# A decoder block on one core: scratch moved out of two load slots, the last output block turned by token tile, one head's two score maps in two PSUM banks, and filler products while experts are chosen

## The chip, the cores and the metric

The kernel runs on one NeuronCore of a Trainium2 chip. A NeuronCore has a matrix engine (TensorE; PE in the profile, PEld for its weight loads), a vector engine (VectorE, DVE), a scalar engine (ScalarE, ACT), GpSimd (POOL), and a queue engine (SyncE, SP) that here only issues transfers. Each engine runs its own list of instructions in order and waits on semaphores. Working memory is SBUF (128 partitions); TensorE writes to PSUM, eight banks of 512 float32 columns per partition. The metric is the device time of one launch in microseconds (us); lower is better.

## The reference

256 tokens of width 2048, float32, one layer:

```python
h = rms_norm(x, g_mix)
proj = h @ w_in                       # 2048 x 6144: dq dk dv sq sk sv, 8 heads each
a = softmax(q1 k1) - lam * softmax(q2 k2)     # differential attention, head size 64, causal
y_diff = rms_norm(a @ dv) @ w_br_diff         # 1024 x 2048
y_sb = stick_breaking(sq, sk, sv) @ w_br_sb   # 1024 x 2048
gates = sigmoid(h @ w_gate)                   # 2048 x 4096
x = x + (gates[0] * y_diff + gates[1] * y_sb) @ w_out
hn = rms_norm(x, g_moe)
group = argmax(softmax(hn @ w_group + b_group))         # 1 of 4 groups
top2 = top_k(hn @ w_router + b_router, within group)    # 2 of 8 experts
x = x + sum over the two experts of weight * (silu(hn @ w_up_gate) * (hn @ w_up)) @ w_down
return rms_norm(x, g_final)                   # 32 experts, each 3 x 2048 x 512
```

The weights are read once. The 32 experts alone are 32 x 3 x 2048 x 512 x 4 bytes = 402.7 MB.

## The kernel before, in words

Everything is written out by hand: each engine's list stands in one block of code, and semaphores tie the lists together. There is no planner; the order of work is the order of the code on each engine and of the transfers on SP's one queue.

**Load slots.** Weights come in slots of 2 MB. Four slots are `ring`; in the expert stage four more lie in memory that earlier stages used: two in `qkv` (slots 4 and 5, elements 4096 to 12287 of `qkv_flat`) and two in `gates` (slots 6 and 7). A slot is filled again when TensorE has counted it free (`slots_used`).

**Dense stages.** The input projection, the gate projection, the branch projections and the output projection multiply 2 x 2 blocks with seven products in place of eight. Products `p1` to `p7` go to fixed banks (`p5` bank 0, `p7` bank 1, `p6` bank 2, `p4` bank 3, `p1` bank 4, `p2` bank 5, `p3` bank 6); VectorE makes the sums of weights (`mix`: `t3`, `t2`, `t1`, `t4`) ahead of them and adds the banks up behind them. The branch and output projections are units u = 0 to 5: 0 to 3 are the branches, 4 and 5 (`LAST`) the two column halves of `w_out`. The sums need scratch: `out_w1`, `out_w2` for weights, `out_s1` to `out_s4` for tokens, most of it in the `qkv` memory that later is slots 4 and 5.

**Attention inside the gate projection.** TensorE goes through 14 gate products per head (7 products of 2 chunks) and puts one small piece of attention (`attend`) behind some of them: `q1`, `q2` (transposes), `d0`, `d1` (the two score maps of the differential head: 64-row products), `z` (stick-breaking scores), `t`, `o`, `s`, `bh`. All pieces write bank 7, and each waits until the one before it has been read (`part_read`).

**Last block and routing.** When the second half of the output projection is done, VectorE adds its banks into `x_tok` in the order tile 1, tile 0 of the third column block (`x_added` 7 and 8), ScalarE squares them for the norm, TensorE turns the block into `x2T` by way of ScalarE (`turn_x2`, `copy_x2`) and finishes the routing logits (`route_block`). VectorE makes the norm, then the logits, the best group, the two best experts (`chosen_b`); TensorE counts ranks with small products (L931, L934); VectorE makes `rank` (L1814 to L1818) and, per group of four experts, the 0/1 matrices that pick tokens (L1833, L1837). GpSimd copies `x_tok` into `x_rows`, 8 copies, for the gather.

**Experts.** 8 groups of 4 experts (`experts`), at most 32 tokens each. Per group TensorE gathers tokens with `pick_norm` (L980), VectorE copies them to `xgT` with the norm's weight (L1846), and the products run in four 32-column strips of the array at once (L1001, L1022; down projection L1040). For the first group the loads are halves of two experts (`fill_first`), and a slot is free again early, after 16 products (L1004). After the first eight slots SP waits for these releases (`load_experts`).

```python
def fill_first(n):                    # L458: loads 0..7 go to slots 4, 5, 6, 7, 0, 1, 2, 3
    s = (n + RING) % MOE_RING
```

## Time and profile before

| | |
|---|---|
| median of 3 runs | 1696.38 us (1695.3 to 1697.07) |
| profiled execution | 1695.28 us, span of its instructions 1693.5 us |
| TensorE busy | 1291.8 us (76%) |
| VectorE, ScalarE, GpSimd busy | 583.7, 221.8, 59.7 us |
| transfers | 526.48 MB, mean 311 GB/s |

The span runs from the first to the last instruction; 1.8 us of the launch lie outside it. A busy share is a mean over the whole span: up to about 750 us the kernel is in its dense stages, behind them in the routing and the experts, and these two halves have different limits.
### The profile page before, as it was taken

To read this page: it belongs to the slowest core of one execution; us is meant where nothing else is said; L and a number is where in the kernel's file an instruction comes from. 1 tells how busy PE (TensorE), PEld (TensorE's weight loads), DVE (VectorE), ACT (ScalarE), POOL (GpSimd) and SP (SyncE) were. 2 spreads that over 40 slices of the span, in tenths; PEclk is the share of its full clock that TensorE was granted. 3 is DMA by queue.
4 is the path that set the end of the run, shared out by engine and by line. 5 is a ranking of instruction groups with operands and counts; after the bars stand their busy time and mean duration, and the time that the engine had idled before them with its cause. 6 is when DMAs were issued, how large, how long until landed. Compare 5 with 4: busy or idle time off the path is not lost.

```text
span 1693.5 us, 15824 instructions
## 1 busy us (share of the span) xinstructions
PE 1291.8 (76%) x5806; PEld 556.5 (33%) x5806; DVE 583.7 (34%) x930; ACT 221.8 (13%) x466; POOL 59.7 (4%) x108
## 2 busy tenths in 40 slices
PE   8999999999999999987475584564664744855745
PEld 4444444445455444443131131131221311311311
DVE  6655445576677876740020020010200200200203
ACT  2000000333233200120010010010100100100101
POOL 0012000001010000110000000000000000000000
PEclk9999999999999999989787797787887877977868
DMA  8555451533444647469999999999999999999996
GB/s 305 196 158 197 156 190 62 218 119 148 149 149 142 206 151 256 139 283 390 429 428 427 427 428 430 428 428 428 428 429 428 429 428 429 429 428 429 427 428 254
DMA packets 63709, 526.48 MB, mean 311 GB/s; under 512 B 5536, under 2 KB 5872, under 8 KB 37680
## 3 DMA queue, kind: packets, MB, share of 16 engines
q1 hardware_dynamic: 62656, 524.31, 76.5%
q0 software_dynamic: 416, 1.38, 0.4%
q8 instruction: 27, 0.44, 0.1%
q10 hardware_dynamic: 592, 0.21, 0.1%
q14 instruction: 18, 0.15, 0.0%
HBM read 523.77 MB, written 2.10 MB: 311 GB/s over the span
## 4 chain that ended last, share of the span: by engine, by line
PE 56%; DMA 38%; SPq 2%; DVE 1%; issue 1%; DVEq 1%; ACT 0%; ACTq 0%
DMA ring<-in_w_up_gate 25%; PE bank L720 14%; DMA ring<-in_w_down 13%; PE bank L818 12%; PE bank L861 11%; PE bank L1022 8%; PE bank L1040 4%; PE bank L694 2%; SPq L456 1%; PE bank L1001 1%; PE bank L761 1%; PE bank L980 1%; DMA x_tok<-in_x 1%; PE bank L971 0%; PE bank L681 0%
## 5 line engine op out<-in xcount | busy, mean ns | idle before, releaser
L1022 PE MATMUL bank<-ring,hT 128*32 128x512 f32 x960 | 135.1, 726 | 109.9 <-DMA ring<-in_w_up_gate 109.9
L1022 PE MATMUL bank<-qkv,hT 128*32 128x512 f32 x480 | 122.7, 669 | 87.2 <-DMA gates<-in_w_up 81.7
L1851 DVE TENSOR_TENSOR small_mem<-small_mem,bank 128x512 f32<-128x512 f32 x8 | 5.5, 688 | 409.0 <-ACT small_mem L1245 409.0
L1040 PE MATMUL bank<-qkv,small_mem 128*32 128x512 f32 x256 | 73.5, 739 | 65.3 <-DMA gates<-in_w_down 65.3
L1022 PE MATMUL bank<-gates,hT 128*32 128x512 f32 x480 | 122.6, 670 | 0.0
L1040 PE MATMUL bank<-ring,small_mem 128*32 128x512 f32 x448 | 64.9, 745 | 71.6 <-DMA ring<-in_w_down 71.6
L818 PE MATMUL bank<-ring,hT 128*128 128x512 f32 x256 | 118.6, 596 | 0.0
L1022 PEld LDWEIGHTS bank<-ring,hT 128*32 128x32 f32 x960 | 34.4, 130 | 205.5 <-issue 115.6
L861 PE MATMUL bank<-ring,qkv 128*128 128x512 f32 x224 | 100.8, 592 | 0.4 <-DVE ring L1593 0.4
L1855 DVE COPY hT<-bank 128x512 f32<-128x512 f32 x14 | 9.0, 686 | 266.1 <-PE bank L1040 266.1
L1022 PEld LDWEIGHTS bank<-qkv,hT 128*32 128x32 f32 x480 | 34.1, 121 | 163.1 <-issue 162.3
L980 PE MATMUL bank<-mask_upto,qkv 128*128 128x128 f32 x512 | 64.7, 287 | 19.1 <-DVEq L1838 19.1
L720 PE MATMUL bank<-gates,small_mem 128*128 128x512 f32 x160 | 75.3, 593 | 0.0
L720 PE MATMUL bank<-ring,small_mem 128*128 128x512 f32 x160 | 75.2, 592 | 0.0
L1040 PE MATMUL bank<-gates,small_mem 128*32 128x512 f32 x256 | 73.5, 739 | 0.0
L980 PEld LDWEIGHTS bank<-mask_upto,qkv 128*128 128x128 f32 x512 | 61.6, 200 | 32.4 <-issue 26.7
L720 PE MATMUL bank<-ring,gates 128*128 128x512 f32 x160 | 71.9, 592 | 0.0
L1846 DVE TENSOR_TENSOR hT<-bank,g_moe_rows 128x256 f32<-128x256 f32 x64 | 27.2, 425 | 105.6 <-PE bank L980 105.6
L971 PE MATMUL bank<-hT,small_mem 128*128 128x512 f32 x128 | 57.6, 600 | 6.3 <-DVE hT L1855 6.3
L818 PEld LDWEIGHTS bank<-ring,hT 128*128 128x128 f32 x256 | 46.2, 190 | 45.6 <-issue 45.2
L818 PE MATMUL bank<-ring 128*128 128x512 f32 x128 | 61.0, 599 | 0.0
L1342 DVE TENSOR_TENSOR gates<-ring 128x1024 f32<-128x1024 f32 x23 | 28.5, 1237 | 89.5 <-PE bank L720 82.5
(303 smaller groups left out, 1594.4 us busy)
## 6 DMA issues: line engine op xcount, KB each, us to landing
ring<-in_w_up_gate SPq DMA_DIRECT2D x62, 2048.0 KB, 21.6
qkv<-in_w_up SPq DMA_DIRECT2D x32, 2048.0 KB, 15.2
gates<-in_w_up SPq DMA_DIRECT2D x30, 2048.0 KB, 24.0
ring<-in_w_down SPq DMA_DIRECT2D x30, 2048.0 KB, 20.1
ring<-in_w_in SPq DMA_DIRECT2D x48, 1024.0 KB, 7.1
ring<-in_w_gate SPq DMA_DIRECT2D x32, 1024.0 KB, 7.3
qkv<-in_w_down SPq DMA_DIRECT2D x16, 2048.0 KB, 17.3
gates<-in_w_down SPq DMA_DIRECT2D x16, 2048.0 KB, 26.1
```

Of the source, the lines that this page charges most:

```text
L456: sp.dma_start(slots[s], src).then_inc(slot_full[s][0], 16)
L694: mm = pe.matmul(bank[n][:], a[:, 2 * c + k], b[:, k], start=(c == 1 and k == 0), stop=(c == CHUNKS - 1 and k == 1))
L720: mm = pe.matmul(bank[n][:], a[:, 2 * c + k], b[:, k], start=(c == 0 and k == 0), stop=(c == CHUNKS - 1 and k == 1))
L761: mm = pe.matmul(bank[7][:, c], qkT[r, 0, t * P:(t + 1) * P], qkT[r, 1, 0:(t + 1) * P], start=True, stop=True)
L818: mm = pe.matmul(bank[product_bank[p]][:], a[:, 2 * c + k], b[:, k], start=(c == 0 and k == 0), stop=(c == CHUNKS - 1 and k == 1))
L861: mm = pe.matmul(bank[4 if (u, p) == (LAST, "p2") else product_bank[p]][:], a[:, 2 * c + k], b[:, k], start=(c == 0 and k == 0), stop=(c = ...
L971: pe.matmul(bank[(2 + n) % 4][:], placeT[:, t * P:(t + 1) * P], y_sb[:, b * BLK:(b + 1) * BLK], start=True, stop=True).then_inc(combined, 1)
L980: mm = pe.matmul(bank[(2, 3, 6, 7)[q % 4]][:, k * P:(k + 1) * P], x_rows[:, t, 2 * q + k], pick_norm[:, t], start=(t == 0), stop=(t == TT ...
L1022: mm = pe.matmul(bank[w][c, :], xgT[:, k, c], weights[j][:, kk], start=(k == 0), stop=(k == KD - 1), tile_position=(0, j * SLOTS))
L1040: mm = pe.matmul(bank[4 + b][c, :], actT[:, f, c], weights[j][:, f % 2 * OUT_BLOCKS + b], start=(f == 0), stop=(f == FF // P - 1), tile_po ...
L1342: dve.tensor_tensor(w1, quarter(c, 0, 1), quarter(c, 0, 0), ALU.subtract).then_inc(weights_mixed, 1)
L1846: dve.tensor_tensor(xgT[:, 2 * q:2 * q + 2], bank[(2, 3, 6, 7)[q % 4]][:, 0:2 * P].rearrange("p (k s) -> p k s", k=2), g_moe_rows[:, 2 * q ...
```

## The change

What it does, by engine:

- **SP.** Scratch is moved so that slots 4 and 5 are unused from the end of the branches on; their first expert loads (`fill_first(0)`, `(1)`) are issued at the end of unit 3, ahead of the second half of `w_out`, in place of at the end of unit 5. The scratch of the output units now lies in elements 0 to 4095 of `qkv_flat` (where `x_rows` comes later), at the end of `small_mem`, and in `mixT` itself.
- **POOL.** Since `x_rows` shares memory with that scratch, its first copy waits for the last `p5` and the last weight sum of unit 5.
- **Scores.** In even heads `d0` and `d1` are one piece: four products, the two maps alternating, map 0 (partitions 0 to 63) into bank 7, map 1 (partitions 64 to 127) into bank 3. Bank 3 is that of `p4`; the piece waits for the reads of the previous `p4` sums, and the next first `p4` waits for VectorE's read of the map (`spare_read`).
- **Last block.** Its transposes go by token tile, tile 1 first. VectorE scales tile 1, ScalarE tile 0; logits follow tile by tile.
- **Routing.** TensorE multiplies `ident` by a part of `w_route` into bank 4, which nobody reads: five products behind the logits, one behind the ranks. The weights of the two experts (`weigh`) are made behind the first group's picks, `slot_id` starts at 2T so that `rank` needs no subtraction, and VectorE's first group stands outside the loop. TensorE's first product waits for each pair of `xgT` blocks only.

```diff
-        out_s1, out_s2, out_s4 = (part(qkv_flat, (8 + n) * KH * P, KH, P) for n in range(3))
-        out_s3 = part(qkv_flat, 7 * KH * P, KH, P)
-        out_w1, out_w2 = (part(qkv_flat, (5 + n) * KH * P, 2, BLK) for n in range(2))
+        br_w1, br_w2 = (part(qkv_flat, (5 + n) * KH * P, 2, BLK) for n in range(2))
+        out_w1, out_w2 = (part(qkv_flat, n * KH * P, 2, BLK) for n in range(2))
+        out_s1, out_s2 = (part(qkv_flat, (2 + n) * KH * P, KH, P) for n in range(2))
+        out_s3 = part(small_mem, 4 * KH * P, KH, P)
+        out_s4 = mixT[:, 0:KH, P:T]
...
                 if n == RING:
+                    sp.wait_ge(*done_when[3, "p3", 1])
+                    fill_first(0)
+                    fill_first(1)
                     sp.wait_ge(mix_turned, 2 * OUT_BLOCKS)
                     fill_first(2)
                     fill_first(3)
...
-            sp.wait_ge(*done_when[LAST, "p3", CHUNKS - 1])
-            sp.wait_ge(out_mixed, len(mixes))
-            fill_first(0)
-            fill_first(1)
...
-            pool.iota(slot_id[:], [[1, SLOTS]], base=0, channel_multiplier=0,
+            pool.iota(slot_id[:], [[1, SLOTS]], base=2 * T, channel_multiplier=0,
...
+                if n == 0:
+                    pool.wait_ge(*done_when[LAST, "p5", CHUNKS - 1])
+                    pool.wait_ge(out_mixed, len(mixes))
                 pool.wait_ge(x_added, OUT_BLOCKS if n < OUT_BLOCKS else n + 1)
...
-                if kind in ("d0", "d1"):
+                if kind == "d0" and head % 2 == 0:
+                    if head:
+                        pe.wait_ge(gate_read, 6 * (head // 2 - 1) + gate_reads["p4"])
+                    else:
+                        pe.wait_ge(product_added, 7 * (TURN_GATE - 1) + in_reads["p4"])
+                    for t in range(TT):
+                        for m in range(2):
+                            r, c = slice(m * HQ, (m + 1) * HQ), slice(t * P, (2 * t + 1) * P)
+                            mm = pe.matmul(bank[(7, 3)[m]][:, c], qkT[r, 0, t * P:(t + 1) * P],
+                                           qkT[r, 1, 0:(t + 1) * P], start=True, stop=True)
+                elif kind in ("d0", "d1"):
...
+                    elif p == "p4":
+                        pe.wait_ge(spare_read, g + 1)
...
-            pe.wait_ge(x_added, 2 * OUT_BLOCKS)
-            for h in range(2):
-                turn_x2(2, h, x2_banks[3][h])
-            route_block(3, 2).then_inc(logits_made, 1)
-
+            for t in (1, 0):
+                pe.wait_ge(x_added, 2 * OUT_BLOCKS - t)
+                for k in range(4):
+                    mm = pe.transpose(bank[x2_banks[3][t]][:, k * P:(k + 1) * P],
+                                      x_cols[:, t, 2, k * P:(k + 1) * P], ident[:])
+                mm.then_inc(turned, 1)
+            for t in (1, 0):
+                if t:
+                    pe.wait_ge(x2_scaled, 1)
+                for k in range(4):
+                    if t == 0:
+                        pe.wait_ge(turned_act, 4 * (OUT_BLOCKS - 1) + k + 1)
+                    mm = pe.matmul(bank[(7, 5)[t]][:, 0:NG + NE], x2T[1][:, k, t * P:(t + 1) * P],
+                                   w_route[:, 8 + k], start=False, stop=(k == 3))
+            mm.then_inc(logits_made, 1)
+
+            def keep_busy(n):
+
+                for _ in range(n):
+                    pe.matmul(bank[4][:], ident[:], w_route_flat[:, 0:BLK], start=True, stop=True)
+
+            keep_busy(5)
             pe.wait_ge(chosen_made, 1)
...
             mm.then_inc(ranks_made, 1)
+            keep_busy(1)
...
-                    if w:
-                        pe.wait_ge(xg_made, 2 * (half + 1))
-                    else:
+                    if not w:
...
+                        if w and kk % 2 == 0:
+                            pe.wait_ge(xg_made, k // 2 + 1)
...
-                    dve.wait_ge(part_made, part_no[("d0", "d1")[m], head])
-                    dve.scalar_tensor_tensor(out=prob[:, m], in0=bank[7][:, 0:3 * P], scalar=HQ ** -0.5,
...
+                    own = m and head % 2 == 0
+                    dve.wait_ge(part_made, part_no["d0" if own else ("d0", "d1")[m], head])
+                    dve.scalar_tensor_tensor(out=prob[:, m], in0=bank[3 if own else 7][:, 0:3 * P],
...
+            dve.wait_ge(turned, 2 * OUT_BLOCKS - 1)
+            dve.tensor_tensor(x2T[1][:, :, P:T], bank[x2_banks[3][1]][:].rearrange("p (k s) -> p k s", k=4),
+                              g_moe_sb[:, 8:12].unsqueeze(2).broadcast_to([P, 4, P]), ALU.mult).then_inc(x2_scaled, 1)
             dve.wait_ge(squared, 2)
...
+                if first:
+                    weigh()
...
-            with dve.Fori(0, GROUPS - 1) as g:
+            experts(0, 0, first=True)
+            with dve.Fori(1, GROUPS - 1) as g:
```

On TensorE, in an even head behind the fourth gate product (bank 0 is `p5`), before (L818 is a gate product, L761 a score product, L764 the piece `z`):

```order
L818 MATMUL bank0<-ring 128x512
L761 MATMUL bank7<-small_mem 128x128 [waits part_read]
L761 MATMUL bank7<-small_mem 128x256
L818 MATMUL bank5<-ring,hT 128x512 [waits slot_full0_1,slot_full0_0,gate_read]
L818 MATMUL bank5<-ring,hT 128x512
L761 MATMUL bank7<-small_mem 128x128 [waits part_read]
L761 MATMUL bank7<-small_mem 128x256
L818 MATMUL bank6<-ring 128x512 [waits slot_full0_1,slot_full0_0,gate_read]
```

The same place in the changed kernel, where L835 is a gate product and L770 a score product:

```order
L835 MATMUL bank0<-ring 128x512
L770 MATMUL bank7<-small_mem 128x128 [waits gate_read,part_read]
L770 MATMUL bank3<-small_mem 128x128
L770 MATMUL bank7<-small_mem 128x256
L770 MATMUL bank3<-small_mem 128x256
L835 MATMUL bank5<-ring,hT 128x512 [waits slot_full0_1,slot_full0_0,gate_read]
L835 MATMUL bank5<-ring,hT 128x512
L835 MATMUL bank6<-ring 128x512 [waits slot_full0_1,slot_full0_0,gate_read]
```

The second pair of score products has moved up beside the first, with the two banks alternating, and one return from score to gate products is gone.

On VectorE, from `weigh` to the first copy of gathered tokens, before (L1807 and L1810 `weigh`, L1814 to L1818 `rank` and its subtraction, L1865 the entry of the loop over groups, L1833 and L1837 the picks):

```order
L1807 SCALAR_TENSOR_TENSOR small_mem<-small_mem 128x2 [waits route_exped]
L1810 RECIPROCAL small_mem<-small_mem 128x2
L1814 SCALAR_TENSOR_TENSOR small_mem<-bank1,small_mem 128x64 [waits ranks_made]
L1816 TENSOR_REDUCE small_mem<-bank1 128x1
L1818 TENSOR_SCALAR small_mem<-small_mem 128x64
L1865 UNCONDITIONAL_BRANCH
L1824 REGISTER_ALU
L1833 ISA [waits place_turned]
L1833 TENSOR_TENSOR small_mem<-slot_id,small_mem 128x128
L1833 ISA
L1833 TENSOR_TENSOR small_mem<-slot_id,small_mem 128x128
L1837 TENSOR_SCALAR mask_upto<-small_mem,rstd 128x128 x2
```

The same stretch in the changed kernel (L1851 and L1853 `rank`, L1877 and L1881 the picks, L1859 and L1862 `weigh`, L1892 the copies):

```order
L1847 TENSOR_TENSOR small_mem<-small_mem 128x64
L1851 SCALAR_TENSOR_TENSOR small_mem<-bank1,small_mem 128x64 [waits ranks_made]
L1853 TENSOR_REDUCE small_mem<-bank1 128x1
L1877 TENSOR_TENSOR small_mem<-slot_id,small_mem 128x128 [waits place_turned]
L1877 TENSOR_TENSOR small_mem<-slot_id,small_mem 128x128
L1881 TENSOR_SCALAR mask_upto<-small_mem,rstd 128x128 x2
L1859 SCALAR_TENSOR_TENSOR small_mem<-small_mem 128x2 [waits route_exped]
L1862 RECIPROCAL small_mem<-small_mem 128x2
L1892 TENSOR_TENSOR hT<-bank2,g_moe_rows 128x256 [waits gathered]
```

`weigh` has moved from ahead of the ranks to behind the picks, and the subtraction, the branch into the loop and its register work no longer lie between `rank` and the picks.

On TensorE, from the last logits to the gather, before (L655 the logits, L931 and L934 the ranks, L980 the gather):

```order
L655 MATMUL bank5<-w_route,small_mem 128x36
L931 MATMUL bank1<-chosen_b,before_b 128x32 [waits chosen_made]
L931 MATMUL bank1<-chosen_b,ones_b 128x32
L931 MATMUL bank1<-chosen_b,before_b 128x32
L934 MATMUL bank1<-chosen_b,ones_b 128x32 x2
L980 MATMUL bank2<-mask_upto,qkv 128x128 [waits rows_made,added,picks_made]
```

The same stretch in the changed kernel (L953 the logits, L960 the filler, L966 and L969 the ranks, L1016 the gather):

```order
L953 MATMUL bank7<-w_route,small_mem 128x36 [waits turned_act] x4
L960 MATMUL bank4<-w_route,ident 128x512 x5
L966 MATMUL bank1<-chosen_b,before_b 128x32 [waits chosen_made]
L966 MATMUL bank1<-chosen_b,ones_b 128x32
L966 MATMUL bank1<-chosen_b,before_b 128x32
L969 MATMUL bank1<-chosen_b,ones_b 128x32 x2
L960 MATMUL bank4<-w_route,ident 128x512
L1016 MATMUL bank2<-mask_upto,qkv 128x128 [waits rows_made,added,picks_made]
```

Six filler products of 512 columns now stand in the two gaps in which TensorE waited for VectorE.

## Rows read from the trace of the kernel before

**Rows 1.** The page: its first line, and the line of GB/s in 40 slices.

```profile
span 1693.5 us, 15824 instructions
...
GB/s 305 196 158 197 156 190 62 218 119 148 149 149 142 206 151 256 139 283 390 429 428 427 427 428 430 428 428 428 428 429 428 429 428 429 429 428 429 427 428 254
```

**Rows 2.** SP's timeline, 725 to 770 us: start, length, issues, idle before.

```profile
732.19 0.88 SPq L461 DMA_DIRECT2D qkv<-in_w_up  x2
...
743.37 5.59 SPq L461 DMA_DIRECT2D ring<-in_w_up_gate  x2
768.15 0.82 SPq L456 DMA_DIRECT2D qkv<-in_w_up  x2
```

**Rows 3.** Stretches of 1 us: busy time by engine, then PEclk, DMA share, GB/s.

```profile
753.00:754.00 1.00, 0.01 (x1) 0.00 (x0) 0.73 (x5) 0.01 (x1) 0.57 (x1) 0.67 1.05 434
...
763.00:764.00 1.00, 0.89 (x5) 0.70 (x4) 0.07 (x1) 0.00 (x0) 0.38 (x2) 0.71 0.96 401
...
766.00:767.00 1.00, 1.00 (x12) 0.26 (x8) 0.00 (x0) 0.00 (x0) 0.57 (x3) 1.00 0.10 41
```

**Rows 4.** TensorE's timeline, 368 to 378 us: an even head (head 2).

```profile
368.11 1.88 PE L818 MATMUL bank<-gates,ring 128*128 128x512 f32 x4
369.83 1.88 PE L818 MATMUL bank<-ring 128*128 128x512 f32 x4
371.64 0.92 PE L761 MATMUL bank<-small_mem 64*128 64x128 f32 x4
...
377.07 0.38 PE L764 MATMUL bank<-small_mem 128*128 128x128 f32 x2
```

**Rows 5.** Timeline of all engines, 698 to 707 us.

```profile
698.61 7.03 POOL L609 COPY qkv<-x_tok 128x512 f32<-128x512 f32 x4 [164.79 <-DVE x_tok L1701]
698.64 2.11 DVE L1606 TENSOR_TENSOR ring<-qkv,ring 128x1024 f32<-128x1024 f32 x1
...
702.88 1.95 PE L861 MATMUL bank<-ring,qkv 128*128 128x512 f32 x4 [0.42 <-DVE ring L1593]
...
706.65 1.21 DVE L1606 TENSOR_TENSOR ring<-qkv,ring 128x1024 f32<-128x1024 f32 x1
```

**Rows 6.** Timeline of all engines, 731 to 741 us.

```profile
735.59 4.22 DVE L1701 TENSOR_TENSOR x_tok<-x_tok,small_mem 128x512 f32<-128x512 f32 x4
...
738.87 1.04 PE L645 MATMUL bank<-ident,x_tok 128*128 128x128 f32 x8
```

**Rows 7.** Timeline of all engines, 748 to 770 us.

```profile
748.60 0.69 DVE L1701 TENSOR_TENSOR x_tok<-x_tok,bank 128x512 f32<-128x512 f32 x1 [1.03 <-PE bank L861]
...
749.34 0.85 PEld L645 LDWEIGHTS bank<-ident,x_tok 128*128 128x128 f32 x8 [1.61 <-DVE x_tok L1701]
...
750.16 0.16 DVE L1303 TENSOR_REDUCE sums<-ssq 128x2 f32<-128x8 f32 x1 [0.88 <-ACTq L1197]
...
751.04 1.98 PE L655 MATMUL bank<-w_route,small_mem 128*128 128x36 f32 x16 [0.61 <-ACT small_mem L1205]
...
753.25 0.42 DVE L1773 SCALAR_TENSOR_TENSOR small_mem<-bank,rstd,b_route 128x36 f32<-128x36 f32 x2
...
757.31 0.21 PE L934 MATMUL bank<-chosen_b,ones_b 128*128 128x32 bf16 x2
...
758.02 0.23 DVE L1814 SCALAR_TENSOR_TENSOR small_mem<-bank,small_mem 128x64 f32<-128x64 f32 x1
...
758.16 0.18 DVE L1816 TENSOR_REDUCE small_mem<-bank 128x1 f32<-128x32 f32 x1
...
759.14 0.49 DVE L1833 TENSOR_TENSOR small_mem<-slot_id,small_mem 128x128 f32<-128x128 f32 x2 [0.49 <-issue]
...
760.28 3.60 PE L980 MATMUL bank<-mask_upto,qkv 128*128 128x128 f32 x16 [2.76 <-DVEq L1838]
...
764.41 3.64 PE L1001 MATMUL bank<-qkv,hT 128*32 128x512 f32 x32 [0.52 <-DVE hT L1846]
...
767.98 2.05 PE L980 MATMUL bank<-mask_upto,qkv 128*128 128x128 f32 x16
```

More of the change, by code:

```diff
@@ L374, in decoder_block @@
             for n in range(per_head):
-                if n in head_parts:
+                if n in head_parts and (head_parts[n], head % 2) != ("d1", 0):
                     parts.append((head_parts[n], head))
@@ L1229, in _ @@
             act.sem_inc(squared, 1)
-            copy_x2(3, 2)
+            act.wait_ge(turned, 2 * OUT_BLOCKS)
+            for k in range(4):
+                act.activation(x2T[1][:, k, 0:P], bank[x2_banks[3][0]][:, k * P:(k + 1) * P], ACT.Copy,
+                               scale=g_moe_sb[:, 8 + k:9 + k]).then_inc(turned_act, 1)
             act.wait_ge(route_shifted, 1)
@@ L1791, in _ @@
             dve.drain()
+            dve.tensor_tensor(shifted[:, :, 0:NG], logits[:, :, 0:NG], bc(best[:, :, 0:1], NG),
+                              ALU.subtract).then_inc(route_shifted, 1)
             for t in range(TT):
```

43 lines of the change are left out of this document (22 added, 21 removed).

## The prediction, made before the changed kernel was run

> **What bounds the kernel now.** I read the page first, then stretches of time around the change of stage, then SP's timeline, then the engines' timelines between these points. The line of GB/s shows two regimes [rows 1]: in the first 18 slices of 42.3 us the transfers run far below their best, and from the 20th to the last but one they stand at 427 to 430 GB/s without a dip. The expert stage is a single stream. Its 402.7 MB at 428 GB/s take 941 us, more than half of the span, and nothing that an engine does inside that stage can move the end unless it starves the stream. So the question is when the stream can run without a break.
>
> It does not do so from its first byte. Eight slots (16.8 MB) are filled ahead; a ninth load needs a free slot. SP issues the last of the eight at about 749 us (743.37 plus 5.59) and the ninth only at 768.15 [rows 2]; in between the transfers run dry, as the stretch 766 to 767 us shows with a DMA share of 0.10 [rows 3]. What frees the slot is TensorE's first expert product, 764.41 plus 3.64 = 768.05 us [rows 7]. From there 385.9 MB are left, 902 us at 428 GB/s, to about 1670 us, and the rest up to 1693.5 is the tail behind the last load. So **each microsecond by which that first release comes earlier is a microsecond of the kernel**, as long as the eight fills have landed by then. The release stands at the end of one chain: the dense stages on TensorE, the last additions, the norm, the routing, the picks, the gather, sixteen products.
>
> In the gate stage TensorE has no idle time at all: its instructions follow each other, 1.72 us per gate product (368.11 to 369.83) [rows 4]. There a piece of work taken from TensorE shortens the chain by its whole length.
>
> **The early fills.** Slots 4 and 5 are loaded at the end of the branches in place of at 732.19 [rows 2]. By itself this is worth nothing: it is the same eight slots, and the release waits for the routing. But in the kernel before the fills end near 766 us [rows 3], so a release more than about 2 us earlier would only put loads behind a queue that is still busy. With 4.2 MB fewer behind 732 us (9.8 us at 428 GB/s) the fills end near 757. The move removes a limit; I count it 0. Its cost is 4.2 MB more in the queue between units 3 and 4. `w_out`'s second half stands behind it, but the two slices there (635 to 720 us) moved 256 and 139 GB/s [rows 1], and 4.2 MB more are 100 GB/s over one slice: 0 too.
>
> **Scores.** Between the product that starts at 369.83 and `z` at 377.07 lie three gate products and two score pieces: 7.24 - 3 x 1.72 = 2.08 us for both [rows 4]. A gate product is four instructions of 512 columns in 1.72 us, so the 768 columns of one piece (128 and 256, two instructions each) are 0.64 us of work by that price. Two pieces are 1.29 us of work, and the rest, 0.8 us, is paid for going from 128-row to 64-row products and back: 0.4 per piece. The change goes there once per even head in place of twice: -0.4. Whether the two maps, now in alternation and in two banks, also run side by side, this trace doesn't show for rows. Lower bound: not at all, -0.4 per even head. Upper bound: wholly, 0.64 of work less, -1.04. The nearest row is the expert product, where strips of columns take turns in the same way: 32 instructions of 512 columns in 3.64 us [rows 7], where one after the other at 0.43 they would take 13.8. So products in different parts of the array do overlap. What may not overlap is the loading of weights: eight loads of 128 columns take 0.85 us [rows 7], and the merged piece has eight. I take 0.85 + 0.4 = 1.25 in place of 2.08, -0.83 per even head, four heads: **-3.3 us** (bounds -1.6 and -4.2).
>
> The Trainium skill ("TensorE: Matmul & The Clock Gate", Part 3, The mechanism) says that products in different row groups run at once and that a weight load overlaps running products only if its row group differs. By it the piece is at most my value, and where the loads overlap too the sum is the upper bound.
>
> New waits: the merged piece asks for the read of bank 3, which in VectorE's list stands ahead of the norm of the previous head and of the reading of the maps; `p4` asks for the map's read, which comes three gate products (5 us) ahead of it. Behind both stands all of TensorE, so they would cost in full if VectorE were late; I count 0.
>
> **GpSimd's copies.** The first four copies ran from 698.61 for 7.03 us, and VectorE's sum beside them took 2.11 us where the same sum later takes 1.21; TensorE then waited 0.42 us for a weight sum [rows 5]. Moved behind the last `p5`, that wait goes: **-0.4 us**. They now lie beside the five bank additions that start the last block. Such an addition (one input in PSUM) beside a copy is not in this trace. Below: no slowing. Above: the 2.11 to 1.21 of the sums, which makes 3.3 us of additions some 2 us longer; but the transposes that need them start at 738.87, and the second of the four additions that start at 735.59 is what they wait for [rows 6]; it ends near 736.9, so 2 us of slack eat nearly all of it, +0.4 at most. I take 0.
>
> The Trainium skill ("SBUF — State Buffer", SBUF: two separate sides) says that VectorE and GpSimd exclude each other only where the VectorE instruction has two SBUF inputs or a fast mode. The 2.11 us sum has two; by that rule the additions from PSUM are not slowed, 0 as taken.
>
> **Last block by token tile.** The logits end at 751.04 + 1.98 = 753.02, but VectorE reads them at 753.25 because its norm, begun at 750.16, ends just then [rows 7]. So earlier logits are worth 0. VectorE's new scaling (128 x 512 from PSUM, 0.69 us like the addition at 748.60) falls into the 0.88 us in which it waits for ScalarE's square [rows 7]: 0, and 0.4 if that cover is gone. What the earlier logits do (some 1.4 us, by shorter ScalarE copies) is to let the filler start near 751.6.
>
> **Routing to picks.** Ranks end at 757.52; `rank` starts at 758.02 because `weigh` stands ahead of it; `rank` ends at 758.34, and the picks start at 759.14, behind the subtraction and 0.49 us of entering the loop [rows 7]. Without these, `rank` starts near 757.6 and the picks 0.1 behind its end, 758.05: **-1.1 us** (0.7 if only the instructions and not the loop's entry are saved). `weigh`, 0.45 us, now lies beside the gather; its consumer on GpSimd feeds the fifth gather block, behind 3.64 us of products: 0.
>
> **First gather and product.** With the picks at 758.05 the gather starts near 759.2. Before, its 16 products took 3.60 us, while the same 16 later took 2.05 [rows 7]: the clock had fallen to half by 753 to 754 us, when TensorE began to wait, and rose again between 763 and 764 [rows 3]. The filler is 5 x 2 instructions of 0.43 = 4.3 us at 2.4 GHz, from 751.6 to 755.9, ahead of the ranks at 757.2; the sixth lies between ranks and gather. If the clock stays up, **-1.6 us**; if not, 0. The wait of 0.52 us for the second `xgT` copy [rows 7] goes, since the first two blocks only need the first copy: **-0.5 us**. If the filler itself meets the low clock for its whole length it takes 8.6 us, to 760.2, and holds the ranks back by 2.7.
>
> **Sum.** -3.3 - 0.4 - 1.1 - 1.6 - 0.5 = -6.9 us. Against the profiled execution, 1695.28, this is 1688.4; the median, 1696.38, is 1.1 higher, its three runs spread over 1.8. I set it against the median: **1689.5 us**. About 0.2%, 3.4 us, is what a measurement of this kernel can tell from no change.
>
> **Rivals.**
> - The clock isn't held. The trace has no filler, and what it shows at the pause behind the logits is a falling clock [rows 3]. Without the 1.6, and with up to half a microsecond of a slow filler ahead of the ranks: -5, 1691.3.
> - The two maps don't overlap: -1.6 in place of -3.3, 1691.2. For: no row shows it for rows of the array. Against: the column strips.
> - The change doesn't move the end: the release comes earlier but the stream doesn't, because the second and third release (SP takes two slots at a time, 9.8 us of stream) lag. Against: after 768 us the line of GB/s has no dip [rows 1]. Then 1696.
> - Slower: each turn from one row group to the other empties the array. The merged piece has three such turns; if one costs x, an even head gains 0.4 - 3x, four of them 1.6 - 12x, against 3.6 us from the rest. From x = 0.43 on nothing is left, at x = 0.75 the kernel takes 1700. For: a change of 128 to 64 rows and back costs 0.4 [rows 4]. Against: the column strips turn for nothing [rows 7].
>
> **How the numbers follow.** Forecast as summed: 0.50. Clock not held: 0.20. No overlap: 0.14. End not moved: 0.10. Turns that empty the array: 0.06. The first three are faster by more than 0.2% (below 1693.0), less a few hundredths for mixtures of the second and third and for scatter: faster 0.79. Same: 0.14, slower: 0.07. The range takes the best bounds (scores -4.2: 1688.6) less 1.1 for the profiled execution, and reaches above to the two rivals together (1693): 1687.3 to 1693.4.
>
> **What would show it.** Right: the piece with two banks takes 1.2 to 1.3 us between gate products; no wait of TensorE near 702; picks some 0.5 us behind the ranks' end in place of 1.6; the gather's 16 instructions in about 2 us at full clock; SP's ninth load near 761. Wrong: a merged piece of 1.7 us or more, a clock of 0.5 under the gather, ranks that start behind the filler instead of behind `chosen_b`, or a gap in the stream after the first release.

## The result: 8.4 us faster

The changed kernel takes 1686.99 us in the median of 6 runs (1686.9 to 1687.77), the kernel before, on the same chip, 1695.37 us (1694.86 to 1697.07, 6 runs): a ratio of 0.995, 95% interval 0.9938 to 0.9962. The direction and the chain were as predicted, the size was not: 1686.99 lies 0.3 us below the range's low end. The profiled execution took 1686.91 us, span 1685.2; before it took 1695.28, so the two traces differ by the same 8.4 us.

**Where the 8.4 us came from.** SP's timeline of the changed kernel (start, length, issues) is the measuring rod, as its issues wait for TensorE's releases:

```profile
603.25 35.25 SPq L448 DMA_DIRECT2D ring<-in_w_out  x8
...
738.28 5.59 SPq L466 DMA_DIRECT2D ring<-in_w_up_gate  x2
759.74 0.82 SPq L461 DMA_DIRECT2D qkv<-in_w_up  x2
```

The ninth load is issued at 759.74 in place of 768.15 [rows 2], 8.41 us earlier, and what follows takes the same time: 1686.91 - 759.74 = 927.17 us, before 1695.28 - 768.15 = 927.13. The first load of `w_out` waits for the last slots of the gate stage; its row before was `607.57 35.25`, so 4.32 us were gained by then. The last fills (`738.28`) stood at 743.37 [rows 2]: 5.09 us by then. From these fills to the ninth load are now 21.46 us, before 24.78: 3.32 us. So the gain has three parts: **4.3 in the gate stage, 0.8 in the output projection, 3.3 from the last additions to the first products**.

**Scores.** TensorE's timeline in the same even head (head 2):

```profile
368.63 1.88 PE L835 MATMUL bank<-ring 128*128 128x512 f32 x4
370.44 0.93 PE L770 MATMUL bank<-small_mem 64*128 64x128 f32 x8
371.30 1.98 PE L835 MATMUL bank<-ring,hT 128*128 128x512 f32 x4
373.12 1.88 PE L835 MATMUL bank<-ring 128*128 128x512 f32 x4
```

Two plain products of 1.72 us and the merged piece lie between 368.63 and 373.12, so the piece costs 4.49 - 3.44 = 1.05 us in all. Before, the two pieces took 2.08 [rows 4], and one alone as much as both now. So the second map costs nothing: 1.04 us less in each of four even heads, 4.2 us. The weight loads of one map before, and of both maps now, in TensorE's timeline:

```profile
371.63 0.52 PEld L761 LDWEIGHTS bank<-small_mem 64*128 64x128 f32 x4 [0.76 <-issue]
```

```profile
370.44 0.52 PEld L770 LDWEIGHTS bank<-small_mem 64*128 64x128 f32 x8 [0.76 <-issue]
```

Eight loads take the time of four: the two maps' loads run side by side too.

**GpSimd's copies.** TensorE's timeline around the place of the old wait:

```profile
696.26 1.88 PE L879 MATMUL bank<-ring,hT 128*128 128x512 f32 x4
697.98 1.88 PE L879 MATMUL bank<-ring,small_mem 128*128 128x512 f32 x4
699.70 0.60 PE L652 MATMUL bank<-ident,x_tok 128*128 128x128 f32 x4
700.14 3.60 PE L879 MATMUL bank<-qkv 128*128 128x512 f32 x8
703.57 1.88 PE L879 MATMUL bank<-ring,hT 128*128 128x512 f32 x4
```

and the same five places in the kernel before, without the second, which stands above [rows 5], at 702.88:

```profile
700.58 1.88 PE L861 MATMUL bank<-ring,hT 128*128 128x512 f32 x4
...
704.67 0.60 PE L645 MATMUL bank<-ident,x_tok 128*128 128x128 f32 x4
705.11 3.71 PE L861 MATMUL bank<-qkv 128*128 128x512 f32 x8
708.66 1.88 PE L861 MATMUL bank<-ring,qkv 128*128 128x512 f32 x4
```

Now each row starts 1.72 us (3.43 for eight instructions, 0.44 for a turn of `x_tok`) behind the one ahead of it. The starts of before are 4.32, 4.90, 4.97, 4.97 and 5.09 us later. So the slow weight sums had cost 0.58 at the wait itself, where its row says 0.42 [rows 5], since idle time is counted from a modelled end that lies behind the moment at which the next product could have started; then 0.07 for starting again and 0.12 inside the next eight instructions: 0.77. In their new place the copies lie beside VectorE's additions from PSUM. The timeline of GpSimd and VectorE there:

```profile
725.42 4.06 POOL L616 COPY qkv<-x_tok 128x512 f32<-128x512 f32 x4 [195.92 <-PE bank L879]
...
727.78 1.28 DVE L1743 TENSOR_TENSOR x_tok<-x_tok,bank 128x512 f32<-128x512 f32 x2
```

The additions with one input in PSUM take 0.64 each, as in the kernel before, where no copy ran beside them (`732.87 1.28`, two of them). The four with two inputs in SBUF, behind the copies, take 4.23, before 4.22 [rows 6]. The copies take 1.02 each in place of 1.76. So the four copies slow nothing in their new place.

**Choice and first products.** The timeline of all engines in that stretch:

```profile
743.50 0.69 DVE L1743 TENSOR_TENSOR x_tok<-x_tok,bank 128x512 f32<-128x512 f32 x1 [1.03 <-PE bank L879]
...
746.65 4.54 PE L960 MATMUL bank<-w_route,ident 128*128 128x512 f32 x10
...
748.09 0.42 DVE L1818 SCALAR_TENSOR_TENSOR small_mem<-bank,rstd,b_route 128x36 f32<-128x36 f32 x2
...
752.05 0.19 PE L966 MATMUL bank<-chosen_b,before_b 128*128 128x32 bf16 x1 [0.86 <-DVE chosen_b L1845]
...
752.14 0.20 PE L969 MATMUL bank<-chosen_b,ones_b 128*128 128x32 bf16 x2
...
752.19 1.10 PE L960 MATMUL bank<-w_route,ident 128*128 128x512 f32 x2
...
752.38 0.22 DVE L1851 SCALAR_TENSOR_TENSOR small_mem<-bank,small_mem 128x64 f32<-128x64 f32 x1 [0.18 <-PE bank L969]
...
752.87 0.49 DVE L1877 TENSOR_TENSOR small_mem<-slot_id,small_mem 128x128 f32<-128x128 f32 x2 [0.17 <-issue]
...
754.01 2.05 PE L1016 MATMUL bank<-mask_upto,qkv 128*128 128x128 f32 x16 [0.71 <-DVEq L1882]
...
755.99 3.64 PE L1037 MATMUL bank<-qkv,hT 128*32 128x512 f32 x32
```

Against [rows 7], from the last addition on: VectorE reads the logits 4.59 us behind it (4.65 before). From the ranks' last product to `rank` 0.24 (0.71), from `rank` to the picks 0.49 (1.12), from the gather to the first product 1.98 (4.13). All else is equal to 0.01. That is 0.06 + 0.47 + 0.63 + 2.15 = 3.31 us. The five fillers end near 751, 0.86 us ahead of the ranks, and the gather's 16 instructions take 2.05 us. The granted clock there (1-us stretches; the last three columns are clock, DMA share, GB/s):

```profile
753.00:754.00 1.00, 0.30 (x1) 0.00 (x0) 0.85 (x4) 0.61 (x1) 0.00 (x0) 1.00 1.08 451
754.00:755.00 1.00, 0.99 (x8) 0.99 (x9) 0.33 (x2) 0.00 (x0) 0.19 (x1) 1.00 0.34 139
755.00:756.00 1.00, 1.00 (x12) 0.88 (x10) 0.42 (x1) 0.00 (x0) 0.00 (x0) 1.00 0.06 25
760.00:761.00 1.00, 1.00 (x11) 1.00 (x10) 0.24 (x1) 0.00 (x0) 0.51 (x3) 1.00 0.99 197
```

It is at its upper level throughout, where it was 0.5 to 0.71 before ([rows 3] and, under the gather, this stretch):

```profile
761.00:762.00 1.00, 1.00 (x7) 1.00 (x6) 0.00 (x0) 0.00 (x0) 0.00 (x0) 0.50 1.03 426
```

The transfers end near 755 and stand empty for four microseconds before the release at 759.74: the fills are no limit any more.

### The profile page after: what moved, and what is told of

Its sections match the earlier page's. It is cut to its first block, busy times and chain, and to the rows that moved or that the text cites. A ratio compares the mean times of both kernels' runs of the same rounds, so it can differ in the third digit from the quotient of the medians.

```text
span 1685.2 us, 15834 instructions
## 1 busy us (share of the span) xinstructions
PE 1291.3 (77%) x5818; PEld 558.3 (33%) x5818; DVE 581.1 (34%) x930; ACT 221.4 (13%) x466; POOL 56.9 (3%) x108
## 4 chain that ended last, share of the span: by engine, by line
PE 56%; DMA 39%; SPq 2%; DVE 1%; issue 1%; DVEq 0%; ACT 0%; ACTq 0%
DMA ring<-in_w_up_gate 25%; PE bank L725 14%; DMA ring<-in_w_down 13%; PE bank L835 12%; PE bank L879 11%; PE bank L1058 8%; PE bank L1076 4%; PE bank L699 2%; SPq L461 1%; PE bank L1037 1%; DMA x_tok<-in_x 1%; PE bank L1016 0%; PE bank L1007 0%; PE bank L686 0%; PE bank L760 0%
## 5 line engine op out<-in xcount | busy, mean ns | idle before, releaser
L835 PE MATMUL bank<-ring,hT 128*128 128x512 f32 x256 | 118.6, 596 | 0.0
L1016 PE MATMUL bank<-mask_upto,qkv 128*128 128x128 f32 x512 | 66.4, 292 | 17.5 <-DVEq L1882 17.5
L1016 PEld LDWEIGHTS bank<-mask_upto,qkv 128*128 128x128 f32 x512 | 63.3, 205 | 31.5 <-issue 27.2
L879 PE MATMUL bank<-ring,qkv 128*128 128x512 f32 x160 | 70.8, 592 | 0.0
L1892 DVE TENSOR_TENSOR hT<-bank,g_moe_rows 128x256 f32<-128x256 f32 x64 | 27.2, 425 | 106.1 <-PE bank L1016 106.1
L835 PEld LDWEIGHTS bank<-ring,hT 128*128 128x128 f32 x256 | 46.2, 190 | 45.6 <-issue 45.2
L835 PE MATMUL bank<-ring 128*128 128x512 f32 x128 | 60.6, 595 | 0.0
```

What stands on the lines that cost most here:

```text
L835: mm = pe.matmul(bank[product_bank[p]][:], a[:, 2 * c + k], b[:, k], start=(c == 0 and k == 0), stop=(c == CHUNKS - 1 and k == 1))
L879: mm = pe.matmul(bank[4 if (u, p) == (LAST, "p2") else product_bank[p]][:], a[:, 2 * c + k], b[:, k], start=(c == 0 and k == 0), stop=(c = ...
L1016: mm = pe.matmul(bank[(2, 3, 6, 7)[q % 4]][:, k * P:(k + 1) * P], x_rows[:, t, 2 * q + k], pick_norm[:, t], start=(t == 0), stop=(t == TT ...
L1892: dve.tensor_tensor(xgT[:, 2 * q:2 * q + 2], bank[(2, 3, 6, 7)[q % 4]][:, 0:2 * P].rearrange("p (k s) -> p k s", k=2), g_moe_rows[:, 2 * q ...
```

## The experiments

The ratios are to the kernel before on the same chip, whose medians there were 1695.4 to 1696.6. Small differences are better read from SP's list of the profiled run than from medians of different chips. From SP's lists: first load of `w_out`, last fills, ninth load, time of the profiled run, median of all runs (us):

| kernel | `w_out` | fills | ninth | profiled | median |
|---|---|---|---|---|---|
| before | 607.57 | 743.37 | 768.15 | 1695.28 | 1695.37 |
| changed | 603.25 | 738.28 | 759.74 | 1686.91 | 1686.99 |
| 1 scores apart | 607.43 | 742.46 | 763.92 | 1691.21 | 1691.21 |
| 2 map by map | 603.14 | 738.16 | 759.62 | 1687.00 | 1687.48 |
| 3 no filler | 603.07 | 738.10 | 760.93 | 1688.28 | 1689.38 |
| 4 late fills | 603.29 | 738.32 | 759.77 | 1687.95 | 1687.43 |
| 5 before, late copies | 607.47 | 742.50 | 767.44 | 1694.83 | 1694.76 |
| 6 before, merged scores | 603.23 | 739.04 | 764.25 | 1691.35 | 1692.38 |
| 7 filler doubled | 603.45 | 738.48 | 763.19 | 1690.60 | 1690.75 |
| 8 routing as before | 603.77 | 738.80 | 762.87 | 1690.19 | 1690.19 |
| 9 all heads merged | 599.28 | 734.31 | 755.76 | 1683.21 | 1683.21 |
| 10 as 8, long tail | 603.68 | 738.71 | 761.26 | 1688.55 | 1688.40 |
| 11 one wait for `xgT` | 603.20 | 738.23 | 760.27 | 1687.40 | 1687.81 |
| 12 as 3, again | 603.56 | 738.59 | 761.98 | 1689.77 | 1689.11 |

The theory from the changed kernel's trace: the end follows the first release, which gained 4.2 by maps that run side by side, 0.8 by the copies, 1.1 by the shorter routing, 2.1 by clock and `xgT`. The rivals: that the scores gained by another way (fewer waits, the scratch), that the filler does nothing for the time, and that the early fills are what pays.

**1. Scores apart in the changed kernel** (ratio to before 0.9971, 0.996 to 0.9982).

```diff
-                if kind == "d0" and head % 2 == 0:
...
-                            mm = pe.matmul(bank[(7, 3)[m]][:, c], qkT[r, 0, t * P:(t + 1) * P],
...
-                    own = m and head % 2 == 0
+                    own = False
```

> The changed kernel, but the score maps of even heads are two pieces in one bank again, as before; all else as changed. Theory (the two maps of a merged piece run wholly side by side and one change of mode is saved, 1.04 us per even head): 4 x 1.04 = 4.2 us slower than the changed kernel, about 1691.2, the piece 1.04 us each again, and the ninth load issued near 763.9 in place of 759.74. Rival (the prediction's sizing, 0.83 per even head): 3.3 us, about 1690.3. Rival (the gate stage became shorter for another reason, the scratch or the waits): 0 to 1 us, about 1687.5.

Measured: 1691.21, the ninth load 4.18 us later, and all of it is there by the first load of `w_out` (607.43). The even head in this kernel, on TensorE:

```profile
371.50 0.92 PE L766 MATMUL bank<-small_mem 64*128 64x128 f32 x4
...
374.27 0.92 PE L766 MATMUL bank<-small_mem 64*128 64x128 f32 x4
```

Two visits again. The merged piece is worth 4.2 us, not 3.3; all else up to the first load of `w_out` is worth 0.14 (607.57 less 607.43).

**2. The same four products in another order** (0.9949, 0.9935 to 0.9962).

```diff
-                    for t in range(TT):
-                        for m in range(2):
+                    for m in range(2):
+                        for t in range(TT):
```

> The changed kernel, but within the merged piece the two products of the first map come ahead of the two of the second, in place of in turns; banks and waits as changed. Theory (maps in different row groups run at once only while they are neighbours in the order: two of the four products then have no partner of the other group beside them): each piece 0.2 to 0.6 us longer, 0.8 to 2.6 us in all, 1687.8 to 1689.6. Rival (the gain is one change of mode less and two banks, whatever the order): 0, 1687.0.

Measured: ninth load at 759.62, no change. The theory, that the maps run side by side only as neighbours, fell. The rival (only one visit less, whatever the order) gave the right number, but its reason does not hold either: one visit less is 0.4 us, not 1.04. What TensorE did with this order stands in its rows for the line of the score products, cut to 0.02 us at 370.52 and to 0.01 us at 370.84 (count: shortest/median/longest ns, first and last start, forms):

```profile
L770 PE MATMUL bank<-small_mem x4: 272/322/373, 370.3 to 370.5; 64*128 64x128 f32 x4
...
L770 PE MATMUL bank<-small_mem x2: 378/378/378, 370.6 to 370.6; 64*128 64x256 f32 x2
```

By the program the 256-column product of the first map stands ahead of the 128-column product of the second. By the records all four 128-column instructions started (370.3 to 370.5) before the first 256-column one (370.6): both maps go at once, each in its own half of the rows.

**3 and 12. No filler** (0.9962, 0.9948 to 0.9975; again 0.9958, 0.9943 to 0.9974).

```diff
-            keep_busy(5)
...
-            keep_busy(1)
```

> The changed kernel without the products into the unread bank (they compute nothing that is read). Theory (they keep TensorE's clock at its upper level through the choice of experts): the gather's 16 instructions take about 3.6 us in place of 2.05, the granted clock under them is 0.5, the first release comes 1.5 to 2 us later, 1688.5 to 1689. Rival (the clock would have stayed up anyway, since the choice is shorter now, or the gather is bound by the xgT copies): 0 to 0.4 us, 1687.0 to 1687.4.

> The kernel without the products into the unread bank once more, for a second profile: its five runs lay between 1688.28 and 1689.88, and the one profiled was the fastest. Theory (the runs differ by when the clock comes back up under the gather and the first product): a run near 1689.4 has its clock back 1 us later against the start of the gather than the 2.5 us of the first profile, its ninth load near 762.0, with everything ahead of the ranks unchanged. Rival (the dense stages differ from run to run): the ninth load's distance to the last fills, 22.83 us in the first profile, stays, and the fills move.

Measured: 1689.38 and 1689.11, 2.1 to 2.4 us slower in the median. Gather and first product in the first profile, on TensorE, and the clock under them:

```profile
753.86 3.40 PE L1014 MATMUL bank<-mask_upto,qkv 128*128 128x128 f32 x16 [1.67 <-DVEq L1880]
757.19 3.64 PE L1035 MATMUL bank<-qkv,hT 128*32 128x512 f32 x32
```

```profile
755.00:756.00 1.00, 1.00 (x7) 1.00 (x6) 0.03 (x1) 0.00 (x0) 0.00 (x0) 0.50 0.04 16
756.00:757.00 1.00, 1.00 (x8) 1.00 (x7) 0.40 (x1) 0.00 (x0) 0.55 (x2) 0.64 0.00 0
```

The same two rows in the second:

```profile
754.33 3.79 PE L1014 MATMUL bank<-mask_upto,qkv 128*128 128x128 f32 x16 [1.66 <-DVEq L1880]
758.04 3.82 PE L1035 MATMUL bank<-qkv,hT 128*32 128x512 f32 x32
```

```profile
758.00:759.00 1.00, 1.00 (x9) 0.32 (x12) 0.42 (x1) 0.00 (x0) 0.68 (x3) 0.77 0.00 0
```

The clock falls, and where it comes back differs: between 756 and 757 us, still under the gather, in the one; in the other between 758 and 759, under the first product, which is longer too, 3.82 us. From the last fills to the ninth load are 22.83 and 23.39 us against 21.46: the filler is worth 1.4 to 1.9 us. The other 0.5 us between the two profiles lies ahead of it (fills at 738.10 and 738.59), so both expectations of the second run were half right. The runs without filler spread over 1.7 us (1688.28 to 1689.95), those of the changed kernel over 0.9.

**4. Late fills** (0.9949, 0.9936 to 0.9963).

```diff
-                    sp.wait_ge(*done_when[3, "p3", 1])
-                    fill_first(0)
-                    fill_first(1)
...
+            sp.wait_ge(*done_when[LAST, "p3", CHUNKS - 1])
+            sp.wait_ge(out_mixed, len(mixes))
+            fill_first(0)
+            fill_first(1)
```

> The changed kernel, but slots 4 and 5 are filled where they were before, behind the last unit's p3, near 727 us; scratch stays moved. Theory (the early fills only take away a limit that the earlier release would just meet): the fills end 34 us after 727 us, near 761, in place of 756, and the ninth load, issued at 759.7 all the same, starts to move 0.3 to 1.5 us later: 1687.3 to 1688.5. Rival (nothing, the fills are still ahead of the release): 1687.0. Rival (the stream has no other slack and the whole 9.8 us of the two loads lie behind it, less the 4 to 5 us that it stands empty now): 5 us, 1692.

Measured: 1687.43. The release stays (759.77), but from it to the end are 1687.95 - 759.77 = 928.18 us, 1.0 more than in the changed kernel. The stretches show why (last three columns clock, DMA share, GB/s):

```profile
756.00:757.00 1.00, 1.00 (x13) 0.37 (x16) 0.42 (x1) 0.00 (x0) 0.00 (x0) 1.00 0.94 393
760.00:761.00 1.00, 1.00 (x11) 1.00 (x11) 0.20 (x1) 0.00 (x0) 0.57 (x3) 1.00 1.04 401
```

Where the changed kernel's transfers stand empty (756 to 760 us), these are full: the fills end just behind the release. In this execution the early fills are worth 1.0 us, a limit that is just met, not the 5 us of the rival. The medians don't show it clearly: 1687.43 is 0.4 above the changed kernel, but experiment 2, whose traced times are those of the changed kernel, stood at 1687.48 on the same chip.

**5. Only the late copies, in the kernel before** (0.9992, 0.9983 to 1.0001).

```diff
+                if n == 0:
+                    pool.wait_ge(*done_when[LAST, "p5", CHUNKS - 1])
+                    pool.wait_ge(out_mixed, len(mixes))
```

> The kernel before, with only GpSimd's first copies moved behind the last p5. Theory (the copies slowed one weight sum, for which TensorE stopped): 0.79 us faster than before, by the starts of TensorE's products on both sides of that sum in the two traces: 1694.6 to 1695.2 where before stands at 1696.0, no wait of TensorE at that place. Rival (the prediction's 0.42, the idle time of the row alone): 1695.6. Rival (the copies slow the additions of the last block instead): 1696.0 or more.

Measured: the ninth load 0.71 us earlier, the last fills 0.87, of which 0.10 were there by `w_out`: 0.77. The end of the profiled run is only 0.45 us earlier, and the interval of the ratio reaches just to 1; what is shown is the vanished wait and the gain up to the last fills. TensorE no longer stops at that place:

```profile
702.21 1.88 PE L864 MATMUL bank<-ring,qkv 128*128 128x512 f32 x4
```

**6. Only the merged scores, in the kernel before** (0.9976, 0.9966 to 0.9985).

```diff
+                if kind == "d0" and head % 2 == 0:
...
+                    for t in range(TT):
+                        for m in range(2):
...
+                            mm = pe.matmul(bank[(7, 3)[m]][:, c], qkT[r, 0, t * P:(t + 1) * P],
```

> The kernel before, with only the score maps of the even heads merged into one piece in two banks. Theory (1.04 us per even head, and the end follows one for one though the fills are not moved): 4.2 us faster than before, 1691.8 where before stands at 1696.0; the ninth load issued near 764.0 in place of 768.15. Rival (without the early fills the first release runs into a queue that is still busy, since the fills end near 766 less 4.2): the full 4.2 on SP's list, but 0 to 1 us of it lost again, 1692 to 1693. Rival (the prediction's 0.83 per head): 1692.7.

Measured: 1692.38 against 1696.6 on the same chip, 4.2 us; at `w_out` 4.34. The ninth load is 3.90 us earlier (764.25), as gather and first product took 3.78 and 3.90 us in place of 3.60 and 3.64 [rows 7]: 0.43 went to a clock that came back later. From the ninth load on the end follows one for one, also with late fills, since here the release is still late.

**7. Twice the filler** (0.9968, 0.9956 to 0.998).

```diff
-            keep_busy(5)
+            keep_busy(10)
```

> The changed kernel with ten products into the unread bank ahead of the ranks in place of five. Five took 4.38 us on the chip and ended 0.86 us ahead of the ranks' input, so ten end near 755.5. Theory (TensorE works in order, so the ranks wait for the filler, while the clock is up either way): ranks start near 755.5 in place of 752.05, the release is 3.4 us later, 1690.4. Rival (the filler costs the experts' path nothing, whatever its length): 1687.0.

Measured: 1690.75, ninth load 3.45 us later, 3.25 of it behind the last fills. The ranks wait for the filler:

```profile
746.85 8.83 PE L960 MATMUL bank<-w_route,ident 128*128 128x512 f32 x20
755.52 0.18 PE L966 MATMUL bank<-chosen_b,before_b 128*128 128x32 bf16 x1
```

**8 and 10. The routing's order of before; the same with a longer filler behind the ranks** (0.9962, 0.9949 to 0.9976; 0.9957, 0.9944 to 0.9971).

```diff
+            dve.wait_ge(route_exped, 2)
...
             dve.wait_ge(ranks_made, 1)
...
-            experts(0, 0, first=True)
-            with dve.Fori(1, GROUPS - 1) as g:
+            with dve.Fori(0, GROUPS - 1) as g:
```

and for the second, besides:

```diff
-            keep_busy(1)
+            keep_busy(3)
```

> The changed kernel with VectorE's routing in the order of before: the weights ahead of the ranks, the group subtraction ahead of the masking, 512 subtracted from the rank, and the loop entered before the first picks. Theory (these stand on the path from the ranks to the picks): 1.1 us slower than the changed kernel (0.7 if the loop's entry hides), 1687.7 to 1688.2, the picks some 1.6 us behind the ranks' end in place of 0.5. Rival (a longer pause also lets TensorE's clock fall again, since the filler ends where it ended): 2.5 to 3 us, 1689.5 to 1690, the gather at 3.6 us. Rival (the choice was waiting for something else): 1687.0.

> The changed kernel with VectorE's routing in the order of before, as in the last comparison of the routing, and three products into the unread bank behind the ranks in place of one, 2.6 us in place of 0.9, so that they end close to the picks. Theory (that comparison lost 3.2 us: 1.2 by the later picks, the rest by a clock that fell in the longer pause): the gather takes 2.05 us again, the release is 1.2 us later than in the changed kernel, 1688.2. Rival (the order of the routing alone costs 3.2 us): 1690.2.

Measured: 1690.19 and 1688.40. From fills to ninth load 24.07 and 22.55, against 21.46: 2.61 and 1.09. The order alone is worth 1.09; the other 1.52 is the clock. TensorE with the short filler:

```profile
752.71 1.10 PE L960 MATMUL bank<-w_route,ident 128*128 128x512 f32 x2
755.64 3.55 PE L1016 MATMUL bank<-mask_upto,qkv 128*128 128x128 f32 x16 [1.83 <-DVEq L1883]
```

and with the longer one:

```profile
752.61 2.82 PE L960 MATMUL bank<-w_route,ident 128*128 128x512 f32 x6
755.54 2.05 PE L1016 MATMUL bank<-mask_upto,qkv 128*128 128x128 f32 x16
```

After a pause of 1.83 us the gather runs at half clock, although five fillers (ten instructions) had gone ahead of the ranks; the stretch 755 to 756 us has 0.70, 756 to 757 has 0.50. With the pause filled it takes 2.05. The five runs of experiment 8 spread from 1687.94 to 1691.37, the fastest as fast as experiment 10, so the loss was probably not the same in each; only one was traced. So the two parts of the change need each other: the one short product behind the ranks was enough with the short routing behind it and not with the long one.

**11. One wait for both copies of `xgT`** (0.9958, 0.9944 to 0.9971).

```diff
+                    if w:
+                        pe.wait_ge(xg_made, 2 * (half + 1))
...
-                        if w and kk % 2 == 0:
-                            pe.wait_ge(xg_made, k // 2 + 1)
```

> The changed kernel with one wait for both copies of gathered tokens ahead of the first products, in place of a wait for each copy ahead of the blocks that need it. Theory: 0.4 to 0.5 us later, the first product starts near 756.4 in place of 755.99, 1687.4. Rival (the products are held by something else, or TensorE's clock suffers): 0, or 1 and more.

Measured: the wait of 0.52 us is back, the ninth load 0.58 us behind where it stood against the fills.

```profile
756.53 3.64 PE L1037 MATMUL bank<-qkv,hT 128*32 128x512 f32 x32 [0.52 <-DVE hT L1892]
```

**9. A better version: odd heads merged too** (0.9927, 0.9913 to 0.994).

```diff
+            if n % 4 == 3 and p == "p1":
+                return gate_product, 6 * (n - 1) + 2
+            return gate_product, 6 * n + gate_order.index(p) + 1 + (n % 4 == 2 and p != "p1")
...
-                if kind == "d0" and head % 2 == 0:
-                    if head:
+                if kind == "d0":
+                    if head % 2:
+                        pe.wait_ge(gate_copied, head // 2 + 1)
+                    elif head:
...
-                            mm = pe.matmul(bank[(7, 3)[m]][:, c], qkT[r, 0, t * P:(t + 1) * P],
+                            mm = pe.matmul(bank[(7, 3 + head % 2)[m]][:, c], qkT[r, 0, t * P:(t + 1) * P],
...
+                if head % 2:
+                    turns.insert(1, turns.pop(len(gate_order)))
```

> The changed kernel with the score maps of the odd heads merged as well. For them a second bank has to be free: the product p1 of the odd head's second pair of slots moves to second place, so that bank 4 is summed up and copied away before the maps. Theory (every merged piece gives 1.04 us and TensorE has no other idle time there): 4 x 1.04 = 4.2 us faster than the changed kernel, 1682.8, ninth load near 755.6; the fills would then end near 756, about at the release, so up to 0.8 of it may be lost again. Rival (the products that move back one place make VectorE or ScalarE late, and TensorE waits for p7 or for the copy of bank 4): some of the 4.2 is eaten, 1684 to 1687. Rival (the copies of the odd heads' chain are late, slower): over 1687.5.

Measured: 1683.21 (1682.73 to 1683.35), 3.8 us below the changed kernel; the ninth load 3.98 us earlier, 3.97 of it by the first load of `w_out`. An odd head on TensorE:

```profile
396.61 1.88 PE L835 MATMUL bank<-gates,ring 128*128 128x512 f32 x4
398.42 0.93 PE L774 MATMUL bank<-small_mem 64*128 64x128 f32 x8
399.27 1.98 PE L835 MATMUL bank<-ring 128*128 128x512 f32 x4
401.09 1.88 PE L835 MATMUL bank<-ring,hT 128*128 128x512 f32 x4
```

The piece costs there what it costs in even heads, and TensorE waits for nothing new.

## Why the prediction was off, step by step

- **What bounds the kernel: right.** In every kernel but the one with late fills the end lies 927.1 to 927.8 us behind the ninth load. The rival that the end doesn't move is out.
- **Scores: the step that failed.** The prediction let the merged piece be bound by "eight loads of 128 columns" and took 1.25 us; the piece took 1.05, the upper bound of the gain, and experiments 1 and 6 give 4.2 us in place of 3.3. The price per load was not the error: [rows 7] give 0.107 us, and the four loads of one map, 0.52 us in all with 0.19 for the last, follow each other at the same 0.11. The error was to put eight in one line: the loads of the two maps overlap as their products do, eight in the 0.52 us of four. The rule weighed there (the Trainium skill, "TensorE: Matmul & The Clock Gate", Part 3, The mechanism: a load overlaps products of another row group) would have given the upper bound, and the trace agrees with it, 1.05 us for the piece. The slower rival, turns that empty the array, is out with the same number.
- **Copies: mis-sized.** 0.77 by the starts and by experiment 5, in place of 0.42, which was read from one idle row and left out the 0.16 of modelled end and the two short delays behind it. Its 0 for the additions of the last block held: 0.64 us each, with copies beside them and without.
- **Routing: 1.1 predicted, 1.10 in the trace, 1.09 in experiment 10.** The parts differ by hundredths: `rank` began 0.04 us behind the end of the ranks, where the prediction put 0.1, and the picks 0.17 behind the end of `rank`, where it put 0.1.
- **Clock and `xgT`: 2.1 predicted, 2.15 in the trace.** One by one: 0.58 for the wait (0.5), 1.4 to 1.9 for the clock (1.6). The prediction saw the risk of a filler that is too long (2.7, though its own 760.2 against ranks at 757.2 makes 3.0; doubled it cost 3.25) and missed the other, a longer pause behind the ranks, which the sixth filler shortens to 0.71 us. No run took out the sixth alone.
- **Early fills and last block: 0 predicted.** The prediction named the limit that the fills remove and let the other terms count in full because of it, which is what happened: without them up to 1.0 us of the gain is lost (experiment 4). Of the last block's new order the trace shows 0.06; no kernel undid it alone, nor the move of the scratch.
- **The start of the sum: wrong by 1.1.** The sum was set against the median of three runs, 1696.38, in place of the profiled 1695.28. Together with 0.9 for the scores, 0.35 for the copies and 0.15 that the trace was already ahead at the gate stage's start or in it, this is the 2.5 us between 1689.5 and 1686.99. That 1.1 was probably scatter of the clock's return, most of which the filler takes away: the kernels whose traces show a fallen clock under the gather (before, 3, 5, 6, 8, 12) spread over 1.5 to 3.4 us, those where it held over 0.9 or less, except experiment 11 with 2.1. This is not shown beyond that; only one execution of each was traced.
- **The range** let only the scores reach their better bound, and its low end is added up wrongly: 1688.6 less 1.1 is 1687.5, not 1687.3. With the 0.35 of the copies and the 0.15 it would have been 1687.0, just where the result lies.

## What to carry to other kernels

Cost a removed stall by the starts of the instructions on both sides of it, not by its idle row, and cost a form that no row shows by both bounds, with both bounds in the range. Where products use half of the array's rows, pair them over the two halves with a bank each: here the second one was free, in either of the two orders tried (whether it needs a bank of its own was not tried). A filler that is to hold the clock should reach close to the work it is for, and end before the input of any product behind it comes.

## What the hardware did that was not expected

- Two score maps in different halves of the rows cost 1.05 us together, as much as one alone, and in either program order. The Trainium skill ("PSUM — Partial Sum Buffer", Engine vs sequencer instructions) says that products start in program order. By that rule the order of experiment 2 would have held each second map back to the first map's last start, 0.54 us behind its first (370.31 and 370.85), some 2.2 us in all (an estimate). The records and the time of that run differ from it, 0 us, and the measurement decides here.
- The clock fell under a pause of TensorE of 1.83 us behind the filler (experiment 8) and stayed up over one of 0.71 us (the changed kernel). In the kernel without filler it came back at another moment in two executions: gather and first product took 3.40 and 3.64 us in one, 3.79 and 3.82 in the other.
- GpSimd's copies took 1.02 us each beside VectorE's additions from PSUM, and neither side was slowed. Beside sums of two inputs in SBUF [rows 5] the mean of 1.76 hides two sizes: the first copy took 1.05, as if alone, while the sum that began beside it took 2.11 in place of 1.21, and the other three copies took 2.04 to 2.06 each. That is what taking turns would look like (1.05 + 1.21 = 2.26, an estimate for one of each); no run here tells it from sharing.
